# Compact gate rows, first halves first, and eight narrow halves of the 14th head's stage moved to the 15th head's

**Trace summary.** The page is one execution under the profiler, slowest core; times in us unless marked ns, Lnnn a source line. Parts: engine busy times, 40 slices in busy tenths (PEclk is TensorE's granted clock), DMA queues, the critical chain, the costliest instruction groups (busy, mean ns, idle before and its releaser), DMA issues. The chain is left out here.

```text
span 933.0 us, 20648 instructions; the slowest of 8 cores (920.6 to 933.0 us)
## 1 busy us (share of the span) xinstructions
PE 815.0 (87%) x8626; PEld 507.9 (54%) x8626; DVE 455.1 (49%) x1404; ACT 229.4 (25%) x535; POOL 140.5 (15%) x235
## 2 busy tenths in 40 slices
PE   5999999999999999999998999987687478756655
PEld 3666665658667777776775667664343223212211
DVE  4734223132237666666665656675216555444342
ACT  3403020211253333333343323332101011000001
POOL 0030000000021111112121111110002244322300
PEclk9999999999999999999999999996787555555555
DMA  8999999999898999999999999999999999999995
GB/s 264 332 223 291 277 335 312 335 317 335 287 284 226 332 275 296 317 316 266 304 326 301 300 320 301 295 340 319 340 318 334 313 336 338 334 332 329 334 335 202
DMA packets 70139, 286.12 MB, mean 307 GB/s; under 512 B 8064, under 2 KB 8256, under 8 KB 61856
## 3 DMA queue, kind: packets, MB, share of 16 engines
q1 hardware_dynamic: 59616, 214.46, 71.1%
q0 software_dynamic: 10256, 70.13, 25.3%
q10 hardware_dynamic: 176, 0.23, 0.1%
HBM read 284.43 MB, written 0.36 MB: 305 GB/s over the span
## 5 line engine op out<-in xcount | busy, mean ns | idle before, releaser
L586 PE MATMUL ps_low<-arena,ring 128*64 128x272 f32 x3392 | 436.1, 399 | 12.5 <-DMA ring<-w_stream 12.5
L586 PEld LDWEIGHTS ps_low<-arena,ring 128*64 128x64 f32 x3392 | 255.4, 139 | 121.0 <-issue 18.6
L1987 DVE SCALAR_TENSOR_TENSOR arena<-arena,ps_high 128x2048 f32<-128x2048 f32 x32 | 73.2, 2287 | 98.1 <-PE ps_high L999 98.1
L659 PE MATMUL ps_low<-ring,arena 128*32 128x256 f32 x1600 | 98.8, 396 | 7.2 <-DMA ring<-w_stream 6.5
L1006 PE MATMUL ps_low<-ring,arena 128*32 128x512 f32 x256 | 61.9, 1058 | 48.4 <-DMA ring<-up,arena 45.7
L1415 DVE SCALAR_TENSOR_TENSOR arena<-arena 128x272 f32<-128x272 f32 (+1 forms) x216 | 94.8, 464 | 2.6
L1032 ACT COPY arena<-ps_low 128x272 f32<-128x272 f32 x51 | 19.7, 387 | 266.4 <-PE ps_low L586 266.4
L659 PEld LDWEIGHTS ps_low<-ring,arena 128*32 128x32 f32 x1600 | 50.8, 113 | 47.3 <-DMA ring<-w_stream 13.6
L586 PEld LDWEIGHTS ps_high<-arena 128*64 128x64 f32 x1276 | 64.1, 141 | 21.5 <-issue 6.9
L999 PE MATMUL ps_high<-hf_hl,token_of 64*128 64x512 f32 x128 | 66.3, 667 | 10.1 <-DVE arena L1987 10.1
L586 PE MATMUL ps_high<-arena 128*64 128x32 f32 (+2 forms) x1276 | 70.5, 232 | 5.0 <-DVE arena L1648 2.6
(11 more groups left out here) (275 smaller groups left out, 806.1 us busy)
## 6 DMA issues: line engine op xcount, KB each, us to landing
ring<-w_stream SPq DMA_DIRECT2D x378, 512.0 KB, 17.1
arena<-w_stream SPq DMA_DIRECT2D x24, 512.0 KB, 18.5
arena<-xT SPq DMA_DIRECT2D x8, 272.0 KB, 7.9
arena<-gcs_scratch POOLq DMA_DIRECT2D x17, 128.0 KB, 8.6
arena<-const SPq DMA_DIRECT2D x1, 950.5 KB, 12.7
arena<-gcs_scratch POOLq DMA_DIRECT2D x1, 512.0 KB, 15.7
arena<-down,arena POOLq DMA_INDIRECT x32, 29.7
ring<-up,arena POOLq DMA_INDIRECT x32, 31.5
```

The source lines that it names most:

```text
L586: last = mm(out[g, :], lhsT[:, g], rhs, start=start, stop=stop)
L659: last = mm(out[i * OWN:(i + 1) * OWN, 0:COLS], tokens, w[:, i * COLS:(i + 1) * COLS], start=(part == 0), stop=(part == KT - 1))
L1987: V.scalar_tensor_tensor(out=rows_in, in0=rows_in, scalar=1.0, in1=ps_high[:, :], op0=ALU.mult, op1=ALU.mult, accum_out=acts[:, t:t + 1]). ...
```

**Starting point.**

| | before |
|---|---|
| median of 3 runs (lowest to highest) | 932.39 us (928.97 to 934.47) |
| the profiled execution's own time | 934.78 us |
| its span, slowest core (all cores) | 933.0 us (920.6 to 933.0) |
| TensorE busy | 815.0 us (87%) |
| VectorE busy | 455.1 us (49%) |
| ScalarE, GpSimd busy | 229.4 us, 140.5 us |
| moved by DMA | 286.12 MB, mean 307 GB/s |
| packets under 512 B, of all | 8064 of 70139 |
| TensorE waits for the experts' up rows | 45.7 us |
| TensorE waits for streamed weights | 12.5 us (wide items), 6.5 us (narrow ones) |

**Task.**

```python
# D_MODEL 2048, SEQ 256, 16 meta tokens; SSD 32 heads, gated DeltaNet (GDN) 16 heads, PEER 8 heads x top 16
h = concat([meta, x])
n = rmsnorm(h, norm_mix_w)
z, xbc, dt, qkv, gate, a, b, merge = split(n @ w_in)
y_ssd = group_rmsnorm(ssd(silu(conv(xbc)), softplus(dt + bias)) * silu(z))
g = -exp(A_log) * softplus(a + bias)          # its cumulative sum per chunk: the GDN gate rows
decay = exp(tril(g_cs[:, None] - g_cs[None, :]))
y_gdn = rmsnorm(gated_delta(q, k, v, g_cs, decay, sigmoid(b))) * silu(gate)
h += (sig(m0) * (y_ssd @ w_branch_ssd) + sig(m1) * (y_gdn @ w_branch_gdn)) @ w_out
h += peer(rmsnorm(h))                         # top-k experts, rows of expert_down / expert_up gathered
out = rmsnorm(h)[:, 16:]
```

**Modification.** It does four things. The order in which the first two wide jobs (rates and B) are streamed and multiplied goes half by half, first halves first; x comes in five parts, with the first weight halves between them, the second part of the constants after eight halves in place of four, and the first norm product after 24 items in place of 20. The gate rows are stored in three compact tensors, one for each reader, and the rows of two heads are read at once (2 KB to each partition), by ScalarE's queue in place of GpSimd's. The core's own tokens are copied out of x by GpSimd in place of a second transfer. In the stages of G, the eight narrow halves in gap 5 of the 14th head's stage are left out there, and stand as four pairs in gaps 1, 3, 5 and 7 of the 15th head's stage, which had only "D" halves. Buffers move so that a pair of rows fits.

```diff
 G_PLAN = ("1111", "111", "111", "111", "111", EIGHT, "1111", "1111", "111", "111", "11")
-G_PLAN_LAST = (11 * ("",), 11 * ("",))
+G_PLAN_LAST = (G_PLAN[:5] + ("",) + G_PLAN[6:], ("", "NN", "", "NN", "", "NN", "", "NN", "", "", ""), 11 * ("",))
...
-P_ENDS = weave(P_PLAN, job("rates", 0) + job("B", 0) + x_jobs(0), job("C", 0))
+_rates, _b = job("rates", 0), job("B", 0)
+P_ENDS = weave(P_PLAN, [_rates[0], _b[0], _rates[1], _b[1]] + x_jobs(0), job("C", 0))
+X_HALF = {0: 0, 2: 1, 3: 2}
+NORM_AT = KT + 2 * QT
 S_ENDS = []
...
 for _h in range(-1, GDN_HEADS):
-    _plan = list(G_PLAN_LAST[_h - GDN_HEADS + 2] if _h >= GDN_HEADS - 2 else G_PLAN)
+    _plan = list(G_PLAN_LAST[_h - GDN_HEADS + 3] if _h >= GDN_HEADS - 3 else G_PLAN)
     for _gap, _d in D_PLAN.get(_h, ()):
...
 CONST_FIRST = CONST["ident"][0]
-X_PARTS = 8
-XK = KT // X_PARTS
+X_CUTS = (0, 2, 4, 8, 12, KT)
+X_PARTS = len(X_CUTS) - 1
+X_PART_OF = [sum(k >= cut for cut in X_CUTS) - 1 for k in range(KT)]
...
         hf_ps = ps_high
-        gcs_d = nc.dram_tensor("gcs_scratch", [64, TC], F32, kind="Internal").ap()
+        s_near_d = nc.dram_tensor("s_own_rows", [1, SSD_HEADS * OWN], F32, kind="Internal").ap()
+        g_first_d = nc.dram_tensor("g_first_rows", [1, GDN_HEADS * FIRST_TOKENS], F32, kind="Internal").ap()
+        g_pair_d = nc.dram_tensor("g_pairs", [GDN_HEADS // 2, 4 * Q], F32, kind="Internal").ap()
...
             for part in range(X_PARTS):
-                ks = slice(part * XK, (part + 1) * XK)
+                ks = slice(X_CUTS[part], X_CUTS[part + 1])
                 sp.dma_start(xT[:, ks, :], xT_d[:, ks, :]).then_inc(X_IN[part], 16)
-                if part == 0:
-                    sp.dma_start(ring[:, 0, :], w_d[0]).then_inc(W_IN[0], 16)
+                if part in X_HALF:
+                    half = X_HALF[part]
+                    sp.dma_start(ring[:, half, :], w_d[half]).then_inc(W_IN[half], 16)
...
             for half in range(N_HALVES):
-                if half == 4:
+                if half == 8:
                     sp.dma_start(const[:, CONST_FIRST:], const_d[:, CONST_FIRST:]).then_inc(K["consts_in"], 16)
...
                     sp.wait_ge(K["narrow_read"], READ_OF[JOB_NO["branch_ssd", 1]])
+                    sp.wait_ge(K["e_done"], 5 * GDN_HEADS)
                     sp.wait_ge(K["vt_done"], GDN_HEADS + len(BATCHES))
...
                         keep(N_KEEP_S + N_KEEP_X + n)
-                if half and half in RING_NO:
+                if half not in X_HALF.values() and half in RING_NO:
                     n = RING_NO[half]
...
             pe.wait_ge(K["cleared"], 5)
-            items(KT + QT)
+            items(NORM_AT)
             pe.wait_ge(K["const_in"], 16)
...
             A(rows[0:64, 8, :], rows[0:64, 5, :], ACT.Exp).then_inc(K["row_exps"], 1)
-            act.dma_start(gcs_d, rows[0:64, 5, :]).then_inc(K["gcs_out"], 16)
+            act.dma_start(s_near_d.rearrange("o (r t) -> (o r) t", t=OWN), rows[0:SSD_HEADS, 5, OWN_AT:TC]).then_inc(K["gcs_out"], 16)
+            act.dma_start(g_first_d.rearrange("o (h t) -> (o h) t", t=FIRST_TOKENS), rows[32:48, 5, PAD:Q]).then_inc(K["gcs_out"], 16)
+            act.dma_start(g_pair_d.rearrange("p (o q) -> (p o) q", q=2 * Q), rows[32:48, 5, Q:TC]).then_inc(K["gcs_out"], 16)
             stream(P_ENDS[5])
+            def load_g(pair):
+                act.dma_start(g_pair[:, :, :, :].rearrange("p h c q -> p (h c q)"),
+                              g_pair_d[pair:pair + 1, :].partition_broadcast(P)).then_inc(K["rows_in"], 16)
+            act.wait_ge(K["gcs_out"], 48)
+            load_g(0)
...
-                act.wait_ge(K["rows_in"], 16 * (h + 1))
+                act.wait_ge(K["rows_in"], 16 * (h // 2 + 1))
+                g_row = g_pair[:, h % 2, :, :]
                 act.wait_ge(K["gm_done"], 2 * (h + 1))
...
                 A(EG[:, OWN:OWN + 1], g_row[:, 0, Q - 1:Q], ACT.Exp).then_inc(K["e_done"], 1)
+                if h % 2 and h + 1 < GDN_HEADS:
+                    act.wait_ge(K["e_done"], 5 * (h + 1))
+                    load_g(h // 2 + 1)
...
             normalise(0)
+            take_raw(0, rates)
             normalise(1)
             sp = K["sp_part"]
-            take_raw(0, rates)
             dve.wait_ge(K["raw_in"], 1)
...
-            def load_g(h):
-                pool.dma_start(g_row[:, :, :], gcs_d[32 + h:33 + h, Q:TC].rearrange("o (c q) -> (o c) q", q=Q)
-                               .partition_broadcast(P)).then_inc(K["rows_in"], 16)
-            pool.wait_ge(K["gcs_out"], 16)
-            pool.dma_start(s_row[:, :, :], bc(gcs_d[0:SSD_HEADS, OWN_AT:TC].unsqueeze(0), [P, SSD_HEADS, OWN])) \
+            for part in range(X_PARTS):
+                pool.wait_ge(X_IN[part], 16)
+            G.tensor_copy(h_own[:, :, :], xT[:, :, L - OWN:L]).then_inc(K["own_kept"], 1)
+            pool.wait_ge(K["own_kept"], 1)
+            pool.wait_ge(K["gcs_out"], 48)
+            pool.dma_start(flat(s_row), s_near_d.partition_broadcast(P)) \
                 .then_inc(K["own_in"], 16)
-            load_g(0)
             pool.wait_ge(K["consts_in"], 16)
...
                     .then_inc(K["s_masked"], 1)
-            pool.dma_start(h_own[:, :, :], xT_d[:, :, L - OWN:L]).then_inc(K["own_in"], 16)
...
-                pool.wait_ge(K["rows_in"], 16 * (h + 1))
+                pool.wait_ge(K["rows_in"], 16 * (h // 2 + 1))
+                g_row = g_pair[:, h % 2, :, :]
                 if h:
...
             exponents(0)
-            pool.dma_start(E0[:, :, :].rearrange("p b (s t) -> p (b s) t", t=FIRST_TOKENS),
-                           bc(gcs_d[32:48, PAD:Q].unsqueeze(0), [P, 2 * SLOTS, FIRST_TOKENS])).then_inc(K["stack_rows"], 16)
+            pool.dma_start(E0[:, :, :].rearrange("p b t -> p (b t)"), g_first_d.partition_broadcast(P)).then_inc(K["stack_rows"], 16)
             for h in range(GDN_HEADS):
...
                 pool.wait_ge(K["e_done"], 5 * (h + 1))
-                if h + 1 < GDN_HEADS:
-                    load_g(h + 1)
                 pool.wait_ge(K["kq_silu"], h + 1)
```

More of the change, by code:

```diff
@@ L305, in build @@
         col_dt, z_all = take(NC, 64), take(KT, OWN)
-        assert top[0] - CONST_SSD >= HW
+        z_end = top[0]
+        assert z_end - CONST_SSD >= HW
         take(-top[0] % 8)
@@ L327, in build @@
         v_act = take(L)
-        top[0] = max(top[0], raw_at + 2 * HW)
-        g_row = take(2, Q)
+        g_pair = take(2, 2, Q)
+        assert top[0] >= raw_at + 2 * HW
         KR = [take(L + OWN) for _ in range(2)]
@@ L357, in build @@
         P2, G1, GT, ET = (take(OWN) for _ in range(4))
-        ZA, ZB = take(2, OWN), take(2, OWN)
+        ZA, ZB = (arena[:, CONST_SSD + HW + n * 2 * OWN:CONST_SSD + HW + (n + 1) * 2 * OWN]
+                  .rearrange("p (i t) -> p i t", t=OWN) for n in range(2))
+        assert CONST_SSD + HW + 4 * OWN <= z_end
         QGS, ATS = ([take(OWN) for _ in range(2)] for _ in range(2))
@@ L425, in build @@
             norm_sq norm_ss norm_std norm_rec normed
-            cleared zeroed folded sp_act sp_part csum row_exps colps colcp gcs_out rows_in own_in s_masked
+            cleared zeroed folded sp_act sp_part csum row_exps colps colcp gcs_out rows_in own_in own_kept s_masked
             k_tap q_tap v_tap kq_silu v_silu q_sqd k0_done v0_done vt_done kt_done kk_done vts_done kts_done
@@ L1047, in _ @@
             for part in range(4):
-                act.wait_ge(X_IN[2 * part], 16)
-                act.wait_ge(X_IN[2 * part + 1], 16)
+                for p in sorted({X_PART_OF[k] for k in range(part * QT, (part + 1) * QT)}):
+                    act.wait_ge(X_IN[p], 16)
                 ks = slice(part * QT, (part + 1) * QT)
@@ L1334, in weigh @@
             def weigh(part):
-                dve.wait_ge(X_IN[part], 16)
-                for k in range(part * XK, (part + 1) * XK):
+                for k in range(part * QT, (part + 1) * QT):
+                    if k in X_CUTS:
+                        dve.wait_ge(X_IN[X_PART_OF[k]], 16)
                     V.tensor_scalar(xw[:, k, :], xT[:, k, :], C["w_mix"][:, k:k + 1], None, ALU.mult).then_inc(K["weighed"], 1)
             for part in range(4):
-                weigh(2 * part)
-                weigh(2 * part + 1)
+                weigh(part)
                 if part:
@@ L1478, in _ @@
             dve.wait_ge(K["colcp"], 5)
+            dve.wait_ge(K["own_kept"], 1)
             V.tensor_scalar(col_ngcs[:, :, :], col_gcs[:, :, :], -1.0, None, ALU.mult).then_inc(K["colcp"], 1)
@@ L1484, in _ @@
             V.tensor_copy(col_te[:, 2, 0:32], col_dt[:, 2, 0:32]).then_inc(K["colcp"], 1)
-            dve.wait_ge(K["gcs_out"], 16)
+            dve.wait_ge(K["gcs_out"], 48)
             V.memset(bx[:, :, 0:PAD], 0.0).then_inc(K["zeroed"], 1)
@@ L1830, in _ @@
                 V.tensor_tensor(m_sum[:, ks, :], m_sum[:, ks, :], branch[:, ks, :], ALU.add).then_inc(K["m_part"], 1)
-            dve.wait_ge(K["own_in"], 32)
+            dve.wait_ge(K["own_kept"], 1)
```

**Forecast.** TensorE was taken to bound the kernel until about 620 us, then chain waits, then transfers until the experts' rows have come. Terms 1.5 + 3 + 1.5 = 6 us, 5.4 kept, gave 927.0 us, range 921 to 933.

**Effect.** About level: a run takes 0.49% less time than it did.

| | before | after |
|---|---|---|
| median, 20 runs each, taken side by side | 933.16 us | 929.03 us |
| ratio (95% interval) | | 0.9951 (0.9940 to 0.9963) |
| span of the profiled execution, slowest core (all cores) | 933.0 us (920.6 to 933.0) | 924.6 us (919.7 to 924.6) |
| mean span of the 8 cores | 927.1 us | 922.7 us |
| moved by DMA | 286.12 MB | 285.78 MB |

The change gains 0.49%, 4.6 us of 933. In some executions of either kernel the cores of a die ran at a lower granted clock and some per cent longer, and every ratio here leaves these executions out. The ratio is not the quotient of the two medians, which differ by 4.1 us; where a gain in us stands beside a ratio, it is worked out from the ratio. The profiled executions differ by 8.4 us on the slowest core, but by 4.4 us in the mean of the cores; core 5 of the kernel before was its latest by 2 us.

A forecast was written before the change was run, and what follows sets the result against it.

The forecast's parts named there:

- the likelier of the forecast's classes: Whole kernel: faster by over 0.5%, chance 0.52, against 0.40 for within 0.5% and 0.08 for slower.
- the two terms of the move: 14th and 15th heads' stages: about 3 of 3.66 us vanish in gaps, and fewer gaps give back 1.5 us of clock.
- The start, 1.5 us: Kernel start: first halves ahead remove TensorE's 2.0 us wait; 1.5 us counted, as the norm chain starts four items later.
- The halves in the next stage's gaps, 3 us: 15th head's stage: eight narrow halves, costing 3.66 us in the stage before, fill TensorE's gaps; about 3 us vanish.
- the clock, 1.5 us: 15th head's stage: groups of 16 records after idle time take 1.94 us against 1.07; fewer gaps give back 1.5 us.
- the step that failed: Before transfers bind: eight gate-row loads instead of sixteen free some 12 us of transfer time, so TensorE's gain gets through.
- strongest way to the other side: 14th head's stage: without eight freed slots the ring drains and transfers idle; 4 us idle beyond the gains gives 936 us.
- The gate rows, nothing of their own: Gate-row loads, sixteen made eight: some 12 us of transfer time freed, only letting other gains through; no term in the sum.

**Why the prediction was right in its sum and wrong in its terms.**

The forecast was 5.4 us less than 932.4 (927.0 us, range 921 to 933); measured were 4.6 us less (ratio 0.9951; the medians are 929.03 and 933.16 us). The range and the direction held; the likelier of the forecast's classes, faster by over 0.5%, was missed by a hair (0.49%, interval 0.37 to 0.60%). The sum behind it was 1.5 us from the new start, 3 us from the halves moved to the 15th head's stage, 1.5 us from a better clock there, and nothing of its own from the gate rows. The runs give another composition. The kernel before with the new order of the first loads and products alone took 3.5 us less (ratio 0.9963), with the compact gate rows alone 4.1 us less (0.9956), with the eight halves moved alone it gained nothing (1.000, interval 0.9982 to 1.0018). The start and the gate rows were sized too small and the two terms of the move too large; that the errors nearly cancelled was luck.

The main cause of the gain is that the transfers, which set the end, are ahead: with the start and the gate rows changed and the halves left where they were, the kernel took 927.99 us against 934.94 (ratio 0.9922, 7.3 us), and had moved 1.30 MB more by 740 us (single profiled executions, which scatter by 0.46 MB). At the 334 GB/s of the experts' part this and 0.34 MB fewer in all are 4.9 us, and its mean span was 4.8 us shorter. Most of the rest of the 7.3 us is that its cores lie closer together: over all executions counted the slowest core ended 6.8 us sooner, the mean of the cores 4.3 us and the quickest 1.2 us. The moved halves then take part of this back.

**The start, 1.5 us.** Right in mechanism, too small. The forecast counted 1.5 of the 2.00 us for which TensorE stood for the second weight half, since the norm product starts four items later. Beside the wait there was its echo: on five of the eight cores the granted clock was at half for part of the next microseconds. On core 5 it was 0.56 of full in the mean from 17 to 20 us, and 1.00 there with the new start alone; 48 records behind the wait took 0.155 us each, where 80 take 0.118 us each in the changed kernel. In the changed kernel the norm product begins 2.8 us sooner, four more items notwithstanding.

**The halves in the next stage's gaps, 3 us, and the clock, 1.5 us.** This is the step that failed. TensorE did gain: with the move alone it came to the output job 2.8 us sooner. But the forecast then let this gain through to the end because fewer loads of gate rows would free some 12 us of transfer time, and that did not do it. The freed time was there (some 17 us by the queues' shares), and still the kernel with the move did not come out ahead of the one without it (0.9951 against 0.9922). Weights come through a ring of 16 slots, and a load is issued when its slot has been read. Eight narrow halves read in one burst at the middle of the 14th head's stage also hand eight slots back. Without the burst the transfers run out of free slots: from 600 to 620 us they were busy for 1.01 before, 0.87 in the changed kernel and 1.00 with the halves put back. The weights come no sooner, and TensorE waits for them in the query job: from 660 to 745 us 5.1 us before, 8.7 in the changed kernel and 6.1 with the halves put back, in the mean of the cores. In the changed kernel the output job's first copy is 7.6 us ahead of before, the last query copy 2.2 us. The clock gave back nothing: the gap of 2.60 us stayed as 2.74, and behind it groups still took 1.94 us.

The prediction had the pause as its strongest way to the other side, at 936 us. It came true in kind and smaller in size: it ate the gain of the move and, by the point estimates (0.9951 with the move, 0.9922 without), some 0.3% of the rest. The intervals overlap, so that a loss by the move is likely and not settled; the 4.5 us that were forecast as its gain are excluded. With four other loads put into the pause the changed kernel came to 0.9931, and the same kernel with the halves put back to 0.9921, with overlapping intervals again.

**The gate rows, nothing of their own.** This term was put at nothing and measured 4.1 us. A load of gate rows took 9.8% of the 16 engines for 15 us and moved 0.13 MB. I counted the freed time only as a condition for the other terms. The forecast was that TensorE bounds the heads' stages until 620 us, and that is so in the mean, but not on the slow cores from 450 us on: on core 5 of the kernel before TensorE stood 2.8 us for weights at 505 to 509 us, and 16 records behind that took 3.44 us for 2.04. With the rows alone changed, the latest core ended its last wide job 3.7 us sooner. The time is that of the slowest core, and there the rows gain most: over all executions counted the slowest core ended 4.3 us sooner, the mean of the cores 1.7 us, and the quickest core 1.7 us later. Why the cores come closer together is not shown.

The Trainium skill's page "DMA: Bandwidth & Descriptors", section "Where 436 GB/s comes from", puts the limit from the chip's memory at about 358 GB/s for each core, half of what the stack that two cores share can give. This case's trace stays below that: 334 GB/s at a share of 0.99 over 160 us (740 to 900 us) in the mean of the eight cores, and the sums above go by this measured rate.

**What to carry to other kernels.**

Where a ring of buffers feeds an engine, a slot given back late is a transfer not issued: before work is moved to a later gap, look at which loads its slots would have started, and at whether the transfers have a backlog there. When the later part is bound by transfers, count the bytes moved by the time that it begins, not the engine's lead. Test the parts of a combined change one by one, since a right total says little about its terms.

**What the runs showed of the hardware.**

- A short wait can cost TensorE twice. After 2.00 us idle at 14.8 us the granted clock on core 5 was 0.56 of full from 17 to 20 us; after waits of 2.8 us in sum it was 0.58 from 509 to 513 us, and 16 records took 3.44 us, not 2.04. It does not always: three of the eight cores stood for 1.7 to 2.7 us between 14 and 17 us too, and their clock stayed at 1.00. The page "TensorE: Matmul & The Clock Gate" of the Trainium skill, section "What's actually happening", names the two rates, 1.2 and 2.4 GHz, and ties them to how busy the engine has been; the trace agrees in that each of these falls came behind idle time.
- Broadcast loads of one row to 128 partitions are dear for their bytes: 0.13 MB took 9.8% of the engines' time over 15 us, where 4.01 MB of weights took 86.3%, about three and a half times as much for each byte. With the rows of two heads in one load, ScalarE's queue, which carries little else, took 1.8% of 928.9 us for 2.25 MB, 7.4 us for each MB, where the weights' queue took 71.4% for 214.46 MB, 3.1 us for each MB: still more than twice as much.
- A pause of the transfers is caught up only in part. With the move alone 0.9 MB less was moved from 600 to 620 us than before, and by 740 us 0.8 MB was still missing, although TensorE came to the output job 2.8 us sooner. Between the changed kernel and the one with the halves put back it was 1.1 MB by 620 us and 0.5 MB by 740 us. All four are means of eight cores in one execution each.
